# A two-layer diffusion trunk on eight cores: MLPs without meetings of the engines at their start and inside, and with some products issued earlier

## The diff under test

The meetings ahead of the MLPs are taken out, and so are those between the two halves of the latent MLPs; the one at the end of each MLP stays. In their place up products wait for the norms of the columns that they read (`after`), and products into PSUM wait for what used the bank last (`left_over`). In the context, the first half (512 tokens) of three up products is issued among the last norm's sums (`up0`), and the second half (`half`) in the usual place. The first down products leave out the last two gates in the context, where they left out the last one; in the latents they now leave out the last one. The norm's results (`a2tm`) are spread over four steps of the output products where it was six.

```diff
@@ a2_rest
         for c in range(KC):
             f, ff = o.tile("fset", 4, ("a_a2", (base["q"], "h", c)))
             o.add("a2tm", c=c, f=f, ff=ff, xdep=None, **base)
-            if c % 4 != 2:
+            if c % 2:
                 yield
@@ order, norm and output products
+            while not S and o.count["bank3"] % 3 != 1:
+                o.tile("bank3", 3, *o.free[("bank3", o.count["bank3"] - 3)])
...
+                    st.norms.append((q, col, n))
...
+            while active:
+                step_gens(active, 1)
+
+            def left_over(bk):
+
+                ring, size, at = ("bank5", 5, bk) if bk < 5 else ("bank3", 3, bk - 5)
+                x = o.count[ring] - 1
+                return o.free[(ring, x - (x - at) % size)]
+
+            early = {}
+            if not S:
+                ld = o.need(ffn[0]["u"][0])
+                left = {bk: left_over(bk) for bk in range(8)}
+                for n in range(3):
+                    x, mf = o.tile("pair", 4, ("d_up", (o.count.get("up", 0) + n, "t2")))
+                    assert x % 4 == n
+                    early[n] = (x, [*mf, *left[2 * n], *left[2 * n + 1]])
+                    o.add("up0", st=st, ld=ld, col=(n % 2) * 256 + n // 2 * 128, m=x, mf=early[n][1], after=[st.norms[0][0]])
+                    next(behind, None)
             if behind:
                 for _ in behind:
                     pass
-            while active:
-                step_gens(active, 1)
-            o.add("bar", n=o.num("bar"))
             o.add("ffn", st=st)
@@ up products
-                                    m, mf = o.tile("pair", 4, ("d_up", (n, "t2")))
+                                    done = 2 * j + part
+                                    if done in early:
+                                        m, mf = early[done][0], ()
+                                    else:
+                                        m, mf = o.tile("pair", 4, ("d_up", (n, "t2")))
+                                        if done == 3:
+                                            mf = [*mf, *left[6], *left[7]]
...
+                                after = [q for q, col, w in fresh if col < c0 + N and col + w > c0]
@@ down products
-                        if not S and co == 0:
-                            o.add("dn1", **halves[-1])
-                            halves[-1]["f0"] = FC - 1
+                        if co == 0:
+                            f1 = FC - 1 if S else FC - 2
+                            if not S:
+                                halves[-1]["mf"] = [*mf, ("d_up", (o.count["up"] - 3, "t2"))]
+                                assert o.count["pair"] % 4 == 0
+                            o.add("dn1", f1=f1, zd=lastfin[0] - 1 if S else lastfin[0] - 2, **halves[-1])
+                            halves[-1]["f0"] = f1
...
                 while active:
                     step_gens(active, 1)
-                o.add("bar", n=o.num("bar"))
+            o.add("bar", n=o.num("bar"))
@@ TensorE
+            elif k == "up0":
+                st, ld = s["st"], s["ld"]
+                pe.wait_ge(ring_sig(ld), ld["i"])
+                pe.wait_ge(sg["a_a2"], (s["after"][0], "h", 7))
+                for name, key in s["mf"]:
+                    pe.wait_ge(sg[name], key)
+                group(pair(s["m"])[:, 0:512], [(wslot(ld)[:, kc, s["col"]:s["col"] + 128], buf[(st.grp, st.L)]["h2"][:, kc, 0:512]) for kc in range(KC)])
...
+                for q in s["after"]:
+                    pe.wait_ge(sg["a_a2"], (q, "h", 7))
...
-                    for t in (0, 512):
+                    for t in (512,) if s["half"] else (0, 512):
...
-                pe.wait_ge(sg["g_z"], s["z"] - 1 if k == "dn1" else s["z"])
+                pe.wait_ge(sg["g_z"], s["zd"] if k == "dn1" else s["z"])
...
-                for f in range(FC - 1) if k == "dn1" else range(s["f0"], FC):
+                for f in range(s["f1"]) if k == "dn1" else range(s["f0"], FC):
```

More of the change, by code:

```diff
@@ L107, in __init__ @@
         self.WV = 128 * self.NKC
+        self.norms = []
         self.gq = 0 if self.even else 2
@@ L739, in order @@
                 late = None
+                fresh = st.norms
                 lastfin = {}
@@ L757, in order @@
                                 ld["done"] = ("p_up", n)
-                                o.add("up", n=n, st=st, ld=ld, col=part * 256 + jj * 128, jc=j + part * FC, c0=c0, N=N, ln=ln, m=m, mf=mf, x=x, xf=xf)
+                                after = [q for q, col, w in fresh if col < c0 + N and col + w > c0]
+                                o.add("up", n=n, st=st, ld=ld, col=part * 256 + jj * 128, jc=j + part * FC, c0=c0, N=N, ln=ln, m=m, mf=mf, x=x, xf=xf,
+                                      after=after, half=not S and 2 * j + part in early)
                             x, xf = o.tile("zt", 7, ("g_z", z)) if S else (parts[1][3], ())
@@ L764, in order @@
                 o.add("fin", **late)
+                st.norms = []
                 active = [a2(st, 1, pc, None) for pc in plans[sbi + 1][0]] if sbi + 1 < len(sblocks) else []
```

## The computation

```python
def adaln(x, shift, scale):
    return rms_norm(x) * (1 + scale) + shift

def conv_ffn(h, w_up, conv_w, conv_b, w_down):
    t = h.shape[1]
    z = h @ w_up
    half = CONV_W // 2
    zp = jnp.pad(z, ((0, 0), (half, half), (0, 0)))
    zc = conv_b + sum(zp[:, i:i + t] * conv_w[i] for i in range(CONV_W))
    a, g = jnp.split(zc, 2, axis=-1)
    return (a * jax.nn.silu(g)) @ w_down

    # in each of the two layers:
    xc = xc + mod_c[5] * conv_ffn(adaln(xc, mod_c[3], mod_c[4]), w_up[layer], conv_w[layer], conv_b[layer], w_down[layer])
    xs = xs + mod_s[5] * conv_ffn(adaln(xs, mod_s[3], mod_s[4]), w_up[layer], conv_w[layer], conv_b[layer], w_down[layer])
```

## The kernel as it stood

| | |
|---|---|
| median of three runs | 3011.48 us (3009.07 to 3012.65) |
| the profiled execution's own time | 3006.19 us |
| its span | 3003.7 us (cores 2995.6 to 3004.3) |
| TensorE products (PE), busy | 2678.6 us, 89% |
| VectorE (DVE) | 1696.7 us, 56% |
| ScalarE (ACT) | 1682.9 us, 56% |
| GpSimd (POOL) | 853.2 us, 28% |
| up products (L1077, psall<-h,ring) | 5632, idle 21.0 us before them, 16.5 of it released by ScalarE's h (L1477) |
| down products (L1334) | 2816, idle 11.4 us before them, released by GpSimd's actT (L1967) |
| granted clock of TensorE, by core | 0.959 to 0.964 of full speed |

### One profiled run, no edit

One profiled execution on the slowest core, in us unless ns is written; L12 is line 12 of the kernel. 1 busy time (PEld: TensorE's weight loads), 2 busy tenths in 40 slices (PEclk: granted clock), 3 DMA queues, 4 the chain that ended last, 5 costly groups with the idle time before them and its releaser, 6 DMA issues.

```text
span 3003.7 us, 48154 instructions; the slowest of 8 cores (2995.6 to 3004.3 us)
## 1 busy us (share of the span) xinstructions
PE 2678.6 (89%) x15726; PEld 1453.3 (48%) x15726; DVE 1696.7 (56%) x2815; ACT 1682.9 (56%) x2255; POOL 853.2 (28%) x810
## 2 busy tenths in 40 slices
PE   3788999999999998888879999999676999868998
PEld 3343333346666664434434666666433444443444
DVE  3464222269739835667766973891445771465752
ACT  1468999756526605589974652660365440594430
POOL 2221000015415534343331541542101342211440
PEclk7899999999999999999999999999788999898999
DMA  9400632225675591031232667659504568341564
GB/s 186 52 1 1 99 57 43 28 29 72 67 82 72 62 94 18 1 43 29 43 43 30 83 66 75 78 66 88 188 15 59 69 75 84 42 60 23 76 72 90
DMA packets 384586, 184.75 MB, mean 62 GB/s; under 512 B 194696, under 2 KB 377944, under 8 KB 384344
## 3 DMA queue, kind: packets, MB, share of 16 engines
q0 software_dynamic: 368320, 151.41, 43.5%
q1 hardware_dynamic: 16024, 30.27, 3.0%
HBM read 317.31 MB, written 15.73 MB: 111 GB/s over the span
## 4 chain that ended last, share of the span: by engine, by line
PE 53%; DVE 16%; ACT 13%; issue 12%; DMA 4%; POOL 1%; DVEq 0%; SPq 0%; ACTq 0%; POOLq 0%
PE psall L1077 25%; PE psall L1334 14%; DVE zt L1837 7%; ACT PT L1435 6%; PE psall L1163 4%; ACT PT L1442 3%; PE psall L1274 2%; DVE zt L1839 1%; PE psall L1293 1%; PE psall L1175 1%; DMA ring<-w_in_even 1%; DMA xst<-xs 1%; PE psall L1236 1%; PE psall L1254 1%; PE psall L1311 1%
## 5 line engine op out<-in xcount | busy, mean ns | idle before, releaser
L1077 PE MATMUL psall<-h,ring 128*128 128x343 bf16 (+2 forms) x5632 | 925.3, 327 | 21.0 <-ACT h L1477 16.5
L1077 PEld LDWEIGHTS psall<-h,ring 128*128 128x128 bf16 x5632 | 548.1, 97 | 398.1 <-issue 27.5
L1485 ACT ACTIVATE zt<-psall,cwT 128x341 f32<-128x341 f32 (+2 forms) x616 | 440.0, 714 | 426.6 <-PE psall L1077 274.8
L1967 POOL TENSOR_TENSOR actT<-zt,zt 128x341 bf16<-128x341 f32 (+2 forms) x308 | 344.5, 1119 | 500.8 <-ACT zt L1492 411.3
L1334 PE MATMUL psall<-actT,ring 128*128 128x341 bf16 (+2 forms) x2816 | 468.8, 328 | 11.4 <-POOL actT L1967 11.4
L1837 DVE SCALAR_TENSOR_TENSOR zt<-psall,cwT,zt 128x341 f32<-128x341 f32 (+2 forms) x616 | 411.3, 668 | 98.9 <-ACT zt L1485 98.3
L1839 DVE SCALAR_TENSOR_TENSOR zt<-psall,cwT,zt 128x341 f32<-128x341 f32 (+2 forms) x616 | 415.8, 675 | 65.4 <-DVE zt L1837 1.8
L1435 ACT ACTIVATE PT<-psall,negB 128x1536 bf16<-128x1536 f32 (+1 forms) x272 | 361.4, 1423 | 26.5 <-PE psall L1274 24.1
L1334 PEld LDWEIGHTS psall<-actT,ring 128*128 128x128 bf16 x2816 | 274.6, 98 | 203.4 <-issue 20.5
L1843 DVE SCALAR_TENSOR_TENSOR xT<-psall,modT,xT 128x342 f32<-128x342 f32 (+1 forms) x128 | 78.9, 617 | 355.4 <-PE psall L1334 355.3
L1442 ACT ACTIVATE PT<-psall,negB 128x1024 bf16<-128x1024 f32 (+1 forms) x183 | 228.8, 1301 | 26.0 <-PE psall L1236 19.8
(11 more groups left out here) (199 smaller groups left out, 2950.5 us busy)
## 6 DMA issues: line engine op xcount, KB each, us to landing
ring<-w_up POOLq DMA_DIRECT2D x132, 512.0 KB, 8.0
ring<-w_down POOLq DMA_DIRECT2D x48, 704.0 KB, 8.9
ring<-w_mod POOLq DMA_DIRECT2D x24, 1024.0 KB, 10.6
xst<-xs SPq DMA_DIRECT2D x16, 512.0 KB, 10.2
ys<-xst SPq DMA_DIRECT2D x16, 512.0 KB, 5.0
ring<-w_in_even POOLq DMA_DIRECT2D x4, 1024.0 KB, 20.1
ring<-w_in_odd POOLq DMA_DIRECT2D x32, 128.0 KB, 5.8
ring<-w_out_odd POOLq DMA_DIRECT2D x16, 256.0 KB, 7.5
```

The lines of the kernel that those rows point to most:

```text
L1077: last = mm(out, lhsT=l, rhs=r, start=(i == 0), stop=(i == len(pairs) - 1))
L1485: ac(out=zt(st, s["x"])[:, 0:ln], in_=bank5(s["m"])[:, 1:1 + ln] if st.S else pair(s["m"]), func=AF.Identity, bias=cwT[:, st.L, 3, jc:jc + ...
L1967: g.tensor_tensor(out=b["actT"][:, s["j"], s["at"]:s["at"] + ln], in0=zt(s["st"], s["xa"])[:, 0:ln], in1=zt(s["st"], s["x"])[:, 0:ln], op= ...
```

## Expected

The prediction took TensorE, busy 89% of the span, to bound the kernel. It summed 4 us (latent meetings), 10 (context up products) and 12 (context down products) to 26 us, so 2985.5 us, range 2977 to 2996.

## On the chip

Change in run time: -1.0%.

| | before | after |
|---|---|---|
| median | 3011.48 us over three runs (3009.07 to 3012.65) | 2980.28 us over four runs (2976.82 to 2982.41) |
| ratio to before | | 0.9897, 95% interval 0.9877 to 0.9916 |
| profiled execution's own time | 3006.19 us | 2982.41 us |
| its span, slowest core | 3003.7 us | 2980.0 us |
| granted clock, by core | 0.959 to 0.964 | 0.962 to 0.965 |

A forecast was written before the change was run, and what follows sets the result against it.

The forecast's parts named there:

- Context, before the down products: TensorE's wait for the gate before the last goes: 4.3 us waiting and 1.7 us cold clock per MLP, 2 x 6 us.
- The term of 0.7 us until VectorE has read the bank: Before the context down products, some 0.7 us of TensorE's 5.00 us wait would remain until VectorE has read the bank.
- Context, before the up products: Three half groups, 24 products or 5.2 us, fill TensorE's wait for the second half of h2; about 2 x 5 us.
- the chain of square, sum, root and h2 stays as long: In the context norm before the up products, this chain's length was taken as unchanged while early products fill the wait.
- a queue of 0.3 us: In the context norm, another 0.3 us may be lost, as the last sum stands behind two early groups.
- A remaining wait of 5 to 6 us leaves the clock cold: Before the context up products 5 to 6 us of waiting remain, so no saving from a warmer clock was counted.
- Latents: 4 us from the meetings: Latent MLPs: waits of 1.22 us before the first up product and 0.93 us between halves, each twice, go.
- The way to a slower end: Early groups delay the norm's sums and chain; loads and norm bursts delay latent output products; some 8 us, 3020 us; slower 0.02.

## Looking back

### Why the prediction was right in its total, and where it missed

The forecast was 2985.5 us, a gain of 26 us; measured were 2980.28 us, a gain of 31 us. The main cause is in the two context MLPs, which give 24.1 of the 28.8 us by which the mean span of the profiled cores fell: TensorE no longer stands 5.0 us for a gate ahead of the down products and then starts them cold, and three half groups of up products fill part of its wait for h2. With the first down products leaving out one gate instead of two, a wait of 5.10 us came back; without the early groups of up products, a wait of 7.98 us stood there again in place of 6.04, and the way to the first down product was 2.9 to 4.2 us longer. The total came out near the forecast partly by luck, as terms that had been left out nearly cancelled, above all in the latents.

- *Context, before the down products: 4.3 us of waiting and 1.7 us of cold clock each.* Right in its mechanism, and near in its sum because its misses partly cancel: 6.6 us were won, 5.0 of waiting and 2.5 of cold clock less 0.9 of a new wait. The term of 0.7 us until VectorE has read the bank was wrong: TensorE went over without a gap. I had taken the awaited read for that of the second product pair from the end; it was that of the third, over at 2470.84 us, and TensorE came at 2473.46. The cold clock was put too low: 1.7 us is what eight cold products lose, but twelve were cold, and the row that the prediction read already had 18 products in 6.56 us where 18 warm ones take 3.9. Without a late load the down stage took 76.1 us where it had taken 78.6. And a wait that I had not seen came in: on some cores 0.8 to 2 us for w_down, the weights, since GpSimd issues those loads behind its last gate while TensorE arrives earlier; on average the stage took 77.0 us.
- *Context, before the up products: 5 us each.* The sum came out right, 5.4 us each: the stretch from the last output product to the 25th up product fell from 19.2 to 12.1 us, and 1.75 us of cold products moved behind it. The step that failed is "the chain of square, sum, root and h2 stays as long", with a queue of 0.3 us. Two larger terms nearly cancelled. Without early groups h2 was complete 10.1 us after the last output product, where it had been 12.4 before the change: the norm of the first half, now in four steps instead of six, gets out of ScalarE's way. That the four steps give the whole 2.3 us is argued from the order of ScalarE's work; no run had six steps and no early groups. And the last sum queues behind the second early group, so that h2 was complete at 12.1 us: 2.0 us of queue, not 0.3. Issued behind the first group, the last sum brought the 25th up product forward by 1.8 us. With six steps again, the early groups themselves waited 3.1 us and the 25th product came 4.3 us later on average.
- *A remaining wait of 5 to 6 us leaves the clock cold.* Right: 6.04 us remained, and in the 3.6 us behind it the granted clock was 0.50, that is 1.2 GHz, with nine products of 512 columns that started some 427 ns apart; in the kernel without early groups 680 warm ones took 146.77 us, 215.8 ns each. The Trainium skill, TensorE: Matmul & The Clock Gate, section "Wait — 56ns, not 53.3ns?", gives 426.7 and 215.7 ns from start to start for such products cold and warm, and both agree with these traces. With the last sum issued earlier 4.32 us of waiting remained, and 12 to 14 products were cold instead of 8 to 10.
- *Latents: 4 us from the meetings.* 4.6 us were measured, but the agreement is luck: 2.9 at the starts, 3.1 in the output products and 2.1 in the up products, less 3.5 in the down products. At the starts 2.4 us had been forecast. Between the halves, where 0.93 us each was forecast, the stage that had ended in the meeting became 1.8 and 1.4 us shorter in a kernel whose latent down products were whole. I overlooked the output products, faster by the four steps (with six steps they took the old time again), and that the first down products of the latents are split too: against the kernel without that split this gains 1.4 us in the up stages (4 x 0.35 us) and costs 6.6 us in the down stages. Without the split the kernel took 2976.68 us.
- *The way to a slower end: loads and bursts of norm work collide, 8 us.* The early groups' queue was real, but some 2 us instead of a loss beyond their worth; the four steps turned out a gain. Loads did not delay the output products; the only new wait for one was that for w_down.

Putting back all six meetings returned waits of 1.22 and 0.93 us in the latents and 0.1 us in the context. In the context the meeting is where the idle time showed, not what made it.

### What to carry to other kernels

Price a barrier by what the bounding engine could do behind it: here six barriers were worth at most 5 us of 31, and the products that were moved across the waits, with the four steps of the norm, the rest. A wait costs its own length and the cold products behind it: 5.0 and 2.5 us ahead of the down products. When work is moved ahead of a dependency chain, check both ends of the queue: that its inputs are ready by then, and that nothing of the chain comes to stand behind it. The Trainium skill, Perfetto Trace Analysis, section "Optimization Strategy", advises interleaving stretches that different engines limit; the early groups do that, and their 24 products brought 2.9 to 4.2 of their 5.2 us. Splitting a group to begin it early can also hurt, when the work that was woven between its parts is pushed into one clump: in the latents the first halves' down stages took 87.0 and 87.3 us with the split and 84.3 and 84.4 without.

### What the runs showed of the hardware

With TensorE busy throughout, the granted clock was 0.82 and 0.83 in two windows of 8 us, some 18 us after a cold start. This was the kernel with the last sum of the norm issued earlier. All four kernels that were profiled on its chip had such stretches in their context MLPs; the changed kernel's profile, and two kernels' on a second chip, had 1.00 in the same place. Such stretches and a longer cold start made the up stage from its 25th product on 150.3 to 155.9 us long, instead of 148.5 to 148.9, in the kernel that had saved 1.8 us ahead of it.

How many products run cold behind a wait did not go by its length alone: 8 to 10 behind 6.04 us, 12 to 14 behind 4.32 us, 12 or 13 behind 5.00 us, 6 to 14 behind 5.10 us, and behind 7.98 us 7 or 8 in three MLPs and 13 or 14 in nine, in one kernel. On three of the six cores with complete records TensorE of the changed kernel waited 0.8 to 1.9 us for the same w_down load in the first context MLP, on the other three not at all; from issue to landing it took 12.1 us on one of the former and 8.2 us on one of the latter.
